# Expert outputs combined by pairs of experts, in two slices of four token tiles, instead of by fours at once

### Which function is being tuned?

```python
def hierarchical_moe(h, w_rg, b_rg, w_re, b_re, w_g, w_u, w_d):
    # each token: the best of 4 groups, and in it the top 2 of 8 experts, with gates
    ...
    def expert_block(args):
        xi, e = args
        return (jax.nn.silu(xi @ w_g[e]) * (xi @ w_u[e])) @ w_d[e]
    yb = lax.map(expert_block, (xb, blk_e)).reshape(P, D)
    y = jnp.zeros((T + 1, D), jnp.float32).at[buf_tok].add(yb.astype(jnp.float32) * buf_gate[:, None])[:T]

x = x + hierarchical_moe(rms_norm(x, norm2_g[l]), ...)
```

### What was edited?

The outputs are combined by pairs of experts. A pair's combine is cut into two slices of four token tiles each, eight groups of matmuls. The first slice stands behind the down projection of the next pair's first expert, the second behind that of its second expert. Behind the last expert, 31, stand the second slice of pair 14 and the whole of pair 15. A group has two matmuls per bank and not four, and there are twice as many adds. The waits for the PSUM banks (`pair_free`, the last down projection), for `SgT` and for `Yb` are changed to fit. `SgT` keeps its eight buffers and `Yb` its four.

```diff
+        def slices(ex):
+            out = []
+            if ex >= 2:
+                t0 = (ex % 2) * 4
+                out = [(ex // 2 - 1, j) for j in range(t0, t0 + 4)]
+            if ex == NEXP - 1:
+                out += [(ex // 2, j) for j in range(8)]
+            return out
+        def slice_end(ex, hf):
+            return 16 * (ex // 2 - 1) + 2 * ((ex % 2) * 4 + 3) + hf + 1
...
             for i in range(8):
-                e.wait_ge(s_acc, 16 * 7 + 2 * (i + 1))
+                e.wait_ge(s_acc, 16 * 15 + 2 * (i + 1))
...
-                elif (ex - 2) % 4 == 3:
-                    e.wait_ge(s_acc, 16 * ((ex - 2) // 4 + 1) - 1 + hf)
+                elif ex >= 4:
+                    e.wait_ge(s_acc, slice_end(ex - 2, hf))
...
-            def combine(quad):
-                e.wait_ge(s_SgT, 4 * quad + 4)
-                e.wait_ge(s_Y0, 4 * quad + 4)
-                e.wait_ge(s_Y1, 4 * quad + 4)
-                for j in range(8):
-                    for hf in range(2):
-                        if j:
-                            e.wait_ge(s_acc, 16 * quad + 2 * (j - 1) + hf + 1)
-                        for nn in range(2):
-                            n = hf * 2 + nn
-                            for q in range(4):
-                                qq = (quad % 2) * 4 + q
-                                t = e.matmul(ps[:, 2 * hf + nn, :], SgT[qq][:, j, :], Yb[q][:, n * 512:(n + 1) * 512], start=(q == 0), stop=(q == 3))
-                        t.then_inc(s_cm, 1)
+            def combine(ex, pair, j):
+                for hf in range(2):
+                    if j % 4 == 0:
+                        e.wait_ge(s_Y0 if hf == 0 else s_Y1, ex + 1)
+                    k = 16 * pair + 2 * j + hf
+                    if k >= 2:
+                        e.wait_ge(s_acc, k - 1)
+                    for nn in range(2):
+                        n = hf * 2 + nn
+                        for q in range(2):
+                            x = 2 * pair + q
+                            t = e.matmul(ps[:, 2 * hf + nn, :], SgT[x % 8][:, j, :], Yb[x % 4][:, n * 512:(n + 1) * 512], start=(q == 0), stop=(q == 1))
+                    t.then_inc(s_cm, 1)
...
                 down(ex)
-                if ex % 4 == 3:
-                    combine(ex // 4)
+                for pair, j in slices(ex):
+                    combine(ex, pair, j)
...
-                if ex >= 8 and ex % 4 == 0:
-                    e.wait_ge(s_cm, 16 * (ex // 4 - 1))
+                if ex >= 8:
+                    e.wait_ge(s_cm, 16 * (ex // 2 - 3))
...
-                if ex >= 4 and ex % 4 == 0:
-                    e.wait_ge(s_cm, 16 * (ex // 4))
+                if ex >= 4:
+                    e.wait_ge(s_cm, 16 * (ex // 2 - 1))
...
-                if ex % 4 == 3:
-                    quad = ex // 4
-                    for j in range(8):
-                        for hf in range(2):
-                            e.wait_ge(s_cm, 16 * quad + 2 * j + hf + 1)
-                            e.tensor_tensor(out=x1[:, j, hf * 1024:(hf + 1) * 1024], in0=x1[:, j, hf * 1024:(hf + 1) * 1024], in1=psf(2 * hf, 2), op=ALU.add).then_inc(s_acc, 1)
+                for pair, j in slices(ex):
+                    for hf in range(2):
+                        e.wait_ge(s_cm, 16 * pair + 2 * j + hf + 1)
+                        e.tensor_tensor(out=x1[:, j, hf * 1024:(hf + 1) * 1024], in0=x1[:, j, hf * 1024:(hf + 1) * 1024], in1=psf(2 * hf, 2), op=ALU.add).then_inc(s_acc, 1)
```

More of the change, by code:

```diff
@@ L723, in down @@
                         e.wait_ge(s_Xe, 2 * (ex + 1) + hf + 1)
-                    elif hf == 0:
-                        e.wait_ge(s_Y0, ex)
                     else:
-                        e.wait_ge(s_Y1, ex)
+                        e.wait_ge(s_acc, slice_end(ex - 1, hf))
                     for fc in range(4):
```

### What did one profiled run look like?

How to read it: one execution, slowest core, us unless ns; L and a number is a source line. 1 busy time by engine, 2 the same in 40 slices (tenths; PEclk the granted TensorE clock), 3 DMA queues, 4 the chain that set the end, 5 groups by cost and what they waited for, 6 DMA issues and landing times.

```text
span 2350.4 us, 32580 instructions; the slowest of 8 cores (2296.9 to 2350.4 us)
## 1 busy us (share of the span) xinstructions
PE 1956.9 (83%) x12962; PEld 1081.4 (46%) x13120; DVE 725.6 (31%) x1220; ACT 471.9 (20%) x718; POOL 294.6 (13%) x559
## 2 busy tenths in 40 slices
PE   3799989879879999999962688797979888796976
PEld 2344454654334444445751444454444545453542
DVE  3521012211632022123431144252524344252523
ACT  4742004872321111101200001101010101101010
POOL 0000001000001000000100112112121212112120
PEclk9999979999989999999866899899989999898998
DMA  8879979994976988777299998989898998989795
GB/s 226 184 94 125 117 99 118 125 110 81 117 117 111 136 122 126 114 193 135 37 116 127 185 199 170 201 178 207 166 206 167 217 210 169 202 173 208 164 209 202
DMA packets 80212, 362.24 MB, mean 154 GB/s; under 512 B 10464, under 2 KB 10592, under 8 KB 73696
## 3 DMA queue, kind: packets, MB, share of 16 engines
q0 software_dynamic: 73440, 321.98, 81.7%
q1 hardware_dynamic: 6624, 38.16, 4.8%
HBM read 607.60 MB, written 74.45 MB: 290 GB/s over the span
## 4 chain that ended last, share of the span: by engine, by line
PE 63%; DMA 23%; issue 4%; DVE 3%; ACT 3%; another core or an unknown queue 2%; POOL 1%; DVEq 0%; ACTq 0%; POOLq 0%; SPq 0%
DMA arena<-wx 16%; PE ps L582 9%; PE ps L747 9%; DMA arena<-wb 6%; PE ps L612 5%; PE ps L597 5%; PE ps L438 5%; PE ps L732 4%; PE ps L419 4%; PE ps L703 4%; PE ps L685 3%; PE ps L471 2%; PE ps L534 2%; PE ps L506 2%
## 5 line engine op out<-in xcount | busy, mean ns | idle before, releaser
L703 PE MATMUL ps<-arena 128*128 128x512 bf16 x1016 | 283.8, 436 | 176.7 <-DMA arena<-wx 132.6
L703 PEld LDWEIGHTS ps<-arena 128*128 128x128 bf16 x1024 | 104.2, 107 | 351.6 <-issue 271.1
L354 POOL DMA_DIRECT2D arena<-wx x258 | 137.7, 547 | 909.5 <-PE ps L703 439.8
L685 PE MATMUL ps<-arena 128*128 128x128 bf16 x4096 | 240.4, 219 | 1.2 <-issue 1.1
L685 PEld LDWEIGHTS ps<-arena 128*128 128x128 bf16 x4096 | 232.4, 98 | 1.6 <-issue 1.6
L747 PE MATMUL ps<-arena 128*128 128x512 bf16 x1008 | 221.9, 379 | 13.0 <-DVE arena L1173 11.8
L582 PE MATMUL ps<-arena 128*128 128x512 bf16 x1002 | 222.8, 382 | 4.1 <-DVE arena L1043 2.8
L1179 DVE TENSOR_TENSOR arena<-arena,ps 128x1024 f32<-128x1024 f32 x128 | 156.3, 1221 | 78.6 <-PE ps L747 78.3
L732 PE MATMUL ps<-arena 128*128 128x512 bf16 x480 | 125.9, 421 | 53.9 <-DMA arena<-wx 47.2
L747 PEld LDWEIGHTS ps<-arena 128*128 128x128 bf16 x1024 | 99.2, 98 | 135.8 <-issue 39.9
L582 PEld LDWEIGHTS ps<-arena 128*128 128x128 bf16 x1024 | 100.7, 98 | 125.6 <-issue 6.5
(11 more groups left out here) (176 smaller groups left out, 1982.6 us busy)
## 6 DMA issues: line engine op xcount, KB each, us to landing
arena<-wx POOLq DMA_DIRECT2D x258, 512.0 KB, 21.0
wb<-wx POOLq DMA_DIRECT2D x63, 1024.0 KB, 24.6
arena<-wb POOLq DMA_DIRECT2D x126, 512.0 KB, 25.1
arena<-wd POOLq DMA_DIRECT2D x104, 512.0 KB, 13.6
arena<-xo SPq DMA_DIRECT2D x16, 1024.0 KB, 13.1
arena<-xp SPq DMA_DIRECT2D x8, 1024.0 KB, 13.4
out<-arena SPq DMA_DIRECT2D x8, 1024.0 KB, 3.9
arena<-g1B SPq DMA_DIRECT2D x1, 1024.0 KB, 9.4
```

The source lines that it names most:

```text
L354: e.dma_start(out=dst[:, q * 2048:(q + 1) * 2048], in_=src[:, q * 2048:(q + 1) * 2048]).then_inc(s_w8[w8slot(j)], 16)
L685: t = e.matmul(psG[:, cc * 128:(cc + 1) * 128], h2[:, j, c_ * 128:(c_ + 1) * 128], Sm[:, j, :], start=(j == 0), stop=(j == 7))
L703: t = e.matmul(ps[:, bank, :], XeT[ex % 2][:, c_, :], w3[:, k, :], start=(c_ == 0), stop=(c_ == 15))
```

### How fast was the old version?

| | us |
|---|---|
| median of 3 runs (lowest to highest) | 2348.06 (2347.76 to 2508.61) |
| the profiled execution | 2351.95 |
| its span, core 0, the slowest | 2350.4 |
| spans of cores 1 to 7 | 2327.9, 2336.4, 2320.0, 2322.6, 2348.3, 2337.5, 2296.9 |
| TensorE / VectorE / ScalarE / GpSimd busy on core 0 | 1956.9 / 725.6 / 471.9 / 294.6 |

### What was predicted before the run?

The prediction took weight loads and TensorE's combines as alternating limits, the DMA queue running dry in combines. 2351.95 - 67.9 (loop) + 3.5 (tail) = 2287.6 us, less 3.9 from profiled run to median: 2284 us, range 2262 to 2320.

### Faster or slower?

Change in run time: -2.7%.

The changed kernel takes 0.9733 of the time before, with a 95% interval of 0.9714 to 0.9752: 2286 us against 2348. Its profiled execution took 2288.84 us (span 2287.3, core 7), 63.1 us less than the 2351.95 of before. Two of its six executions, and one of the four of the kernel before, were slow ones (a die at a lower granted clock, the time longer) and count in none of these numbers. The forecast was 2284 us.

A forecast was written before the change was run, and what follows sets the result against it.

The forecast's parts named there:

- The bound: Expert loop: a combine frees no weight slot for 27.8 us, the DMA queue runs dry; 74 us of DMA lost.
- The loads at the rate of both cores busy: Expert loop: 176.2 MB at 205 GB/s take 859.5 us instead of 927.4, 30.7 us per expert, gain 67.9 us.
- TensorE's 28.2 us per expert under that cover: Expert loop: TensorE needs 28.2 us per expert instead of 25.5, hidden 2.5 us under the loads' 30.7 us.
- The step of the adds: Combine slices: VectorE's adds limit and step by 1.29 us per group, the hand-over of 1.27 us just hidden.
- Rival 1: Combine slices: adds step by 2.0 us, TensorE needs 32 us per expert and ends last; time 2320 us, chance 0.16.
- rival 2: Combine slices: TensorE's clock falls to 1.2 GHz, 35.3 us per expert; time 2419 us, 3% slower, chance 0.07.
- The tail: Behind the last down projection: 24 groups instead of 16, adds +1.5 us and last store's wait +2, together +3.5.
- The queue stays filled: Expert loop: a slice ends 13.5 us after the down projection's start, with three or more loads still queued; no idle DMA.

### Why was the prediction right, and which terms were off?

- **The bound** (the queue runs dry while a combine holds the slots): shown by the full DMA share after, and by the half loads, with which the sign of the change turns round. That fours in spread parts gain as much (0.9728) shows that it is the spreading and not the pairs.
- **The loads at the rate of both cores busy**, 205 GB/s: measured 203 on core 7, 204 on core 6. The term was mis-sized by a little: 869.8 us and not 859.5, so the gain in the loop was 57.6 and not 67.9. In reads it is 203 x 290.5 / 176.2 = 335 GB/s, 6% under the share of 358 that the Trainium skill gives (HBM Reference, the table at the head). The measurement decides, as in the prediction.
- **TensorE's 28.2 us per expert under that cover**: 28.3 us measured where nothing else is waited for, and the cover shown by two doses of added matmuls. That a few experts are set by TensorE cost next to nothing: in the one shown the DMA share is still 1.00.
- **The step of the adds**, 1.29 us: 1.25. The reason given was off by a hair. The hand-over from add to matmul to add was computed rightly at 1.27 us, but the add beside it takes 1.23 and not 1.29, so the hand-over is not quite hidden: it closes the round of 2.50 us, of which two adds fill 2.44. (The two adds in 2.58 us of the earlier trace rows hold a pause between them.) Rival 1, a step above 1.8, didn't come.
- **The clock** (rival 2): the granted clock is 1.00 in the two experts shown and 0.98 over the loop, where it was 0.93. With eight matmuls per group it is 1.00 as well. The rule of the Trainium skill on PSUM-queue depth-cycling (TensorE: Matmul & The Clock Gate) did not come true here, with pauses of 0.35 us in 2.5.
- **The tail**, +3.5 (1.5 for the adds, 2 for the last store): +2.8 between the two slowest cores, +1.9 in the mean of the cores. The adds took 31.7 us from the end of the down projection, 0.8 more than before, and SyncE's last wait grew by 3.0. The down projection itself was 1.1 us shorter than that of core 0 before, which the sum did not hold.
- **What the sum did not hold**: 8.3 us by which the slowest core began the loop earlier. Two different cores are compared there, 0 and 7; in the mean of the cores it is 2.0. The total of 2284 is so close to 2286 by luck, because this and the mis-sized loads nearly cancel (+8.3 and -10.3).
- **The queue stays filled**: right for the slices. It did not carry over to the fours in two parts: there I looked at the length of each hold, 14 to 15 us, and not at the four loads that were queued when the second one began, and the queue ran dry.

### What carries over to other kernels?

When a ring holds one step's weights, look at each stretch in which the compute engine frees no slot, and compare it with the time of the loads that are queued when it begins. Here 24 us with four loads queued ran dry, and 21 us behind a down projection mostly did not. Work that comes once in several steps costs load time if it is done in one long piece, and hardly any if it is spread, even when the spread version has more instructions. Before spreading, add up what the engine needs per step: here 2.8 us dearer was free only because the loads left 2.5 to 3 us.

### What did the runs show that I had not expected?

- Two shorter holds in one turn are nearly as bad as a long one: with the parts on both sides of gate and up, the share was 0.00 from 1688 to 1691 us, and three quarters of the gain were lost.
- The rate at a full DMA share is no constant. With half of the DMAs shortened from 2048 to 1792 columns it was 197 GB/s at 1.02, with whole rows 200 to 204 from run to run. Which part of a DMA's cost stays fixed was not measured further.
- Placing one slice ahead of the last down projection took 12 us off the tail and put 5 on the last expert.
